# Hybrid decoder step: part of the dense experts' first product moved into the choice of experts

### What does this kernel compute?

```
def one(xb):
    q = (xb @ w_q).reshape(blk, PEER_HEADS, 2, PEER_KDIM // 2)
    s = jnp.einsum('thcd,hcnd->thcn', q, sub_keys)
    s1, i1 = lax.top_k(s[:, :, 0], PEER_TOPK)
    s2, i2 = lax.top_k(s[:, :, 1], PEER_TOPK)
    cand = (s1[..., :, None] + s2[..., None, :]).reshape(blk, PEER_HEADS, PEER_TOPK * PEER_TOPK)
    sc, ci = lax.top_k(cand, PEER_TOPK)
    e1 = jnp.take_along_axis(i1, ci // PEER_TOPK, axis=-1)
    e2 = jnp.take_along_axis(i2, ci % PEER_TOPK, axis=-1)
    eidx = e1 * N_KEYS + e2
    g = jax.nn.softmax(sc, axis=-1)
    act = jax.nn.gelu(jnp.einsum('td,thkd->thk', xb, u_tab[eidx]))
    return jnp.einsum('thk,thkd->td', g * act, v_tab[eidx])
```

### What does the change do?

In each layer the first product and the gelu of chunks 0 to 27 are done inside the choice, by `ahead(count)`: 8 chunks behind the queries of the third tile, 4 behind the scores of `slot 0`, 12 between the gates of chunks 0 to 15, 4 behind the last scores. Their U chunks (512 KB each) land in two buffers by turns, one in `hn` (the decode tile) and one in `gain`. The results wait in the half of `G` that the gates of the second range fill later. When the choice is over, one VectorE instruction multiplies all 28 results by their gates, and the dense loop of these chunks has gates and `second` alone, with no U load, no `first`, no gelu and no multiplication per chunk. The V loads of the first two chunks start as before. The remaining 100 chunks are done as before, and the gathered rows are consumed one by one as before. Some one-hot buffers move to other places.

```diff
--- before.py
+++ after.py
@@ -74,6 +74,8 @@
 DP = DEC * PH
 DK = DEC * SEL // P
 DG = 2 * DK // GRP
+AHEAD = 28
+UCHUNKS = (NCH - AHEAD) // CB
 
 
 
@@ -333,10 +335,10 @@
             return v.rearrange("p (a b c) -> p a b c", a=shape[0], b=shape[1])
         return v.rearrange("p (a b c d) -> p a b c d", a=shape[0], b=shape[1], c=shape[2])
 
-    e2o0 = [halves(8192 + i * OT * P // 2, OT // 2, P, 2) for i in range(2)]
-    e1o0 = [halves(8192 + 1024 + i * 384, 3, OT // 2, CH, 2) for i in range(2)]
-    hit0 = [halves(off, OT // 2, CH, 2) for off in (8192 + 1792, 10240)]
-    pairs0 = area[:, 8192 + 1920:8192 + 2048].bitcast(BF16).rearrange("p (a b) -> p a b", b=2)
+    e2o0 = [halves(18432 + i * OT * P // 2, OT // 2, P, 2) for i in range(2)]
+    e1o0 = [halves(18432 + 1024 + i * 384, 3, OT // 2, CH, 2) for i in range(2)]
+    hit0 = [halves(off, OT // 2, CH, 2) for off in (18432 + 1792, 15360)]
+    pairs0 = area[:, 18432 + 1920:18432 + 2048].bitcast(BF16).rearrange("p (a b) -> p a b", b=2)
 
     eB = area[:, 28808:28808 + 640].bitcast(BF16).rearrange("p (a b) -> p a b", a=5)
     cfT = at(28808 + 640, P)
@@ -363,6 +365,8 @@
     cT = at(25600, 2, DT * P)
     ring = [at(30488 + i * D, D) for i in range(6)] + [hn[:, i, :] for i in range(2)]
     xrep = gain[:, :]
+    acts = G[1][:, 0:AHEAD, :]
+    uahead = [hn[:, TILES, :].rearrange("p (k c) -> p k c", k=KD), gain[:, :].rearrange("p (k c) -> p k c", k=KD)]
 
     ps = [ctx.enter_context(nc.psum_tensor(f"ps{i}", [P, 512], F32)) for i in range(8)]
 
@@ -437,6 +441,7 @@
     u_landed = [sem(f"u_landed{i}") for i in range(4)]
     v_landed = [sem(f"v_landed{i}") for i in range(2)]
     first_done = sem("first_done")
+    ahead_landed = [sem(f"ahead_landed{i}") for i in range(2)]
     gelu_done = sem("gelu_done")
     coefs_ready = sem("coefs_ready")
     second_done = sem("second_done")
@@ -456,7 +461,7 @@
 
     A_Q = 2 * (TILES + 1) + TILES + 1 + DEC
     A_QB = 2 * (TILES + 1) + 3 * (TILES + 1) + 2 * 2 * RB + 2 * TILES + DEC + 1
-    A_PEER = 2 * (TILES + 1) + PH + 1 + HC // 4 * (2 * TILES - 1) + DT + 2
+    A_PEER = 2 * (TILES + 1) + PH + 1 + HC // 4 * (2 * TILES - 1) + DT + 2 + AHEAD
     A_CG = A_QB + 2 * HEADS + 2 * HEADS * TILES + 4 * RB + A_PEER + 2 * (TILES + 1) + 2 * KD
     A_BG = A_CG + 2 * KD
 
@@ -516,15 +521,41 @@
             sp.wait_ge(scalar_dmas, 16 * (8 + 2 * l))
             for j in range(4):
                 sp.dma_start(wqs[j], ins[f"wq{l}"][j]).then_inc(wq_landed, 16)
+            table_u, table_v = ins[f"peer_ut{l}"], ins[f"peer_v{l}"]
+            for n in range(AHEAD):
+                if n == 0:
+                    sp.wait_ge(dec_rows_spread, l + 1)
+                elif n == 1:
+                    sp.wait_ge(dots_ready, l * (GT + 1) + 1)
+                else:
+                    sp.wait_ge(gelu_done, l * NCH + n + 1)
+                sp.dma_start(uahead[n % 2], table_u[n * P:(n + 1) * P, :, :]).then_inc(ahead_landed[n % 2], 16)
+
+            def u_chunk(first_row, c, used):
+                wait_apart(sp, go, first_done, used)
+                sp.dma_start(us[c], table_u[bass.ds(first_row, P), :, :]).then_inc(u_landed[c], 16)
+
+            def v_chunk(first_row, c, used):
+                wait_apart(sp, go, second_done, used)
+                sp.dma_start(vs[c % 2], table_v[bass.ds(first_row, P), :]).then_inc(v_landed[c % 2], 16)
+
             sp.wait_ge(scores_ready, (l + 1) * (TILES + 1))
-            with sp.Fori(0, NCH // CB) as j:
+            for n in range(2):
+                v_chunk(n * P, n, l * NCH + n + 1)
+            sp.wait_ge(gates_in_psum, l * NCH + CH + 2)
+            for n in range(AHEAD, AHEAD + 2):
+                u_chunk(n * P, n % CB, l * NCH + n + 1)
+            for n in range(2, AHEAD):
+                v_chunk(n * P, n % CB, l * NCH + n + 1)
+            with sp.Fori(0, UCHUNKS - 1) as j:
                 for c in range(CB):
-                    wait_apart(sp, go, first_done, j * CB + (l * NCH + c + 1))
-                    sp.dma_start(us[c], ins[f"peer_ut{l}"][bass.ds(j * (CB * P) + c * P, P), :, :])\
-                        .then_inc(u_landed[c], 16)
-                    wait_apart(sp, go, second_done, j * CB + (l * NCH + c + 1))
-                    sp.dma_start(vs[c % 2], ins[f"peer_v{l}"][bass.ds(j * (CB * P) + c * P, P), :])\
-                        .then_inc(v_landed[c % 2], 16)
+                    n = AHEAD + c
+                    u_chunk(j * (CB * P) + (n + 2) * P, (c + 2) % CB, j * CB + (l * NCH + n + 3))
+                    v_chunk(j * (CB * P) + n * P, c, j * CB + (l * NCH + n + 1))
+            for n in range(NCH - CB, NCH):
+                if n + 2 < NCH:
+                    u_chunk((n + 2) * P, (n + 2) % CB, l * NCH + n + 3)
+                v_chunk(n * P, n % CB, l * NCH + n + 1)
 
         tables(0)
         sp.wait_ge(peer_done, 1)
@@ -856,6 +887,19 @@
                                       e1[c % 2][:, part, i // 2, :, i % 2], start=(part == 0), stop=(part == 2))
                 m.then_inc(gates_in_psum, 1)
 
+            begun = [0]
+
+            def ahead(count):
+
+                for n in range(begun[0], begun[0] + count):
+                    pe.wait_ge(ahead_landed[n % 2], 16 * (l * AHEAD // 2 + n // 2 + 1))
+                    b = abank()
+                    for k in range(KD):
+                        m = pe.matmul(b[:, 0:DT * P], uahead[n % 2][:, k, :], hT[:, k, 0:DT * P],
+                                      start=(k == 0), stop=(k == KD - 1))
+                    m.then_inc(act_bank_full, 1)
+                begun[0] += count
+
             last_queries()
             got = na[0]
             pe.wait_ge(act_bank_free, got)
@@ -884,6 +928,7 @@
             q2 = queries(2)
             pe.wait_ge(act_bank_full, na[0])
             pe.sem_inc(queried, 1)
+            ahead(8)
 
             pe.wait_ge(dec_coefs_ready, l + 1)
             b0, b1 = vbank(), vbank()
@@ -896,18 +941,22 @@
             pe.wait_ge(rows_free, (l * GROUPS + DG + 2) * GRP)
             pe.sem_inc(dve_bank_full, 2)
             scores(0, q1)
+            ahead(4)
             turn(0)
             pe.wait_ge(dve_bank_free, nv[0])
             for n in range(CH // 2):
                 gates(l * NCH + n, n, e2o0, e1o0)
+                if n % 4:
+                    ahead(1)
             scores(1, q2)
+            ahead(4)
             turn(1)
             for n in range(CH // 2, CH):
                 gates(l * NCH + n, n, e2o0, e1o0)
             def first(n, c):
 
                 wait_apart(pe, go, gelu_done, n + 1)
-                wait_apart(pe, go, u_landed[c], (n - c) * 4 + 16)
+                wait_apart(pe, go, u_landed[c], (n - c) * 4 + (16 - 4 * (l + 1) * AHEAD))
                 for k in range(KD):
                     m = pe.matmul(ps[c % 2][:, 0:DT * P], us[c][:, k, :], hT[:, k, 0:DT * P],
                                   start=(k == 0), stop=(k == KD - 1))
@@ -926,7 +975,23 @@
             pe.wait_ge(chosen, (l + 1) * (TILES + 2))
             for i in range(4):
                 pe.matmul(ps[2 + i][:, :], ones[:, :], cT[:, :, :], start=True, stop=False, skip_group_check=True)
-            first(l * NCH, 0)
+            pe.sem_inc(first_done, AHEAD)
+            pe.wait_ge(coefs_ready, l * NCH + AHEAD + 2)
+
+            def second_ahead(n):
+
+                pe.wait_ge(v_landed[n % 2], 16 * (l * NCH // 2 + n // 2 + 1))
+                for t in range(DT):
+                    for h in range(2):
+                        m = pe.matmul(ps[2 + 2 * t + h][:, :], G[0][:, n, t * P:(t + 1) * P],
+                                      vs[n % 2][:, h * 512:(h + 1) * 512], start=False, stop=False, skip_group_check=True)
+                m.then_inc(second_done, 1)
+
+            for n in range(AHEAD):
+                if n == AHEAD - 1:
+                    first(l * NCH + AHEAD, 0)
+                gates(l * NCH + n + CH, n % CB, e2oh, e1oh)
+                second_ahead(n)
 
             def chunks(j, r, more=True):
                 for c in range(CB):
@@ -937,7 +1002,8 @@
                         gates(n + CH, c, e2oh, e1oh)
                     second(n, c)
 
-            for r in range(RANGES):
+            chunks(CH // CB - 1, 0)
+            for r in range(1, RANGES):
                 with pe.Fori(0, CH // CB - (r == RANGES - 1)) as j:
                     chunks(j, r)
             chunks(CH // CB - 1, RANGES - 1, more=False)
@@ -1163,6 +1229,17 @@
                 act.copy(G[:, :, bass.ds(tok, OT)],
                          ps[6 + c % 2][:, 0:OT * CH].rearrange("p (t e) -> p e t", t=OT)).then_inc(gates_in_sbuf, 1)
 
+            begun = [0]
+
+            def ahead(count):
+
+                for n in range(begun[0], begun[0] + count):
+                    b = take()
+                    step(act.activation(acts[:, n, :], b[:, 0:DT * P], ACT.Gelu_apprx_tanh))
+                    act.sem_inc(act_bank_free, 1)
+                    act.sem_inc(gelu_done, 1)
```

(50 more changed lines are left out.)

### Where does the old version spend its time?

One profiled execution on the slowest core, in us unless ns is written; L12 is line 12 of the kernel. 1 busy time (PEld: TensorE's weight loads), 2 busy tenths in 40 slices (PEclk: granted clock), 3 DMA queues, 4 the chain that ended last, 5 costly groups with the idle time before them and its releaser, 6 DMA issues.

```text
span 3818.8 us, 57228 instructions
## 1 busy us (share of the span) xinstructions
PE 3186.9 (83%) x17422; PEld 2041.2 (53%) x17422; DVE 2681.0 (70%) x5879; ACT 404.1 (11%) x955; POOL 1683.9 (44%) x1447
## 2 busy tenths in 40 slices
PE   7948885897289999999989899893599998999997
PEld 3532122385256656656655686692356665566554
DVE  3887765367977788887766512389877788877777
ACT  1111112011111100000000100111111100000000
POOL 1446661011046655566566200010266556666674
PEclk9969997998599999999999999995699999999999
DMA  4678883412069999999999626321299999999998
GB/s 142 227 244 323 290 300 128 105 56 78 29 263 368 365 361 364 366 366 359 353 372 406 255 85 48 115 90 62 95 380 368 365 365 362 364 378 366 393 410 330
DMA packets 299184, 1021.21 MB, mean 267 GB/s; under 512 B 57805, under 2 KB 58229, under 8 KB 295870
## 3 DMA queue, kind: packets, MB, share of 16 engines
q0 software_dynamic: 188928, 687.95, 48.8%
q1 hardware_dynamic: 84928, 324.07, 22.1%
q10 hardware_dynamic: 25214, 7.72, 2.3%
HBM read 1013.90 MB, written 5.72 MB: 267 GB/s over the span
## 4 chain that ended last, share of the span: by engine, by line
PE 52%; DMA 24%; DVE 16%; issue 4%; SPq 2%; ACT 1%; DVEq 0%; POOL 0%; ACTq 0%
DMA area<-peer_ut_in 21%; PE ps L912 15%; PE ps L921 13%; PE ps L653 5%; PE ps L816 5%; PE ps L665 4%; PE ps L738 4%; DMA area<-cache_k_in,area 3%; PE ps L855 2%; DVE area L1337 2%; DVE area L1345 2%; PE ps L828 2%; DVE area L1644 1%; SPq L526 1%; DVE hn L1753 1%
## 5 line engine op out<-in xcount | busy, mean ns | idle before, releaser
L912 PE MATMUL ps<-hT,area 128*128 128x256 f32 x4096 | 968.4, 391 | 181.4 <-DMA area<-peer_ut_in 180.8
L912 PEld LDWEIGHTS ps<-hT,area 128*128 128x128 f32 x4096 | 784.6, 195 | 458.8 <-issue 356.4
L571 POOL DMA_INDIRECT area<-peer_u_in,area x396 | 529.9, 1338 | 1004.2 <-DVE area L1749 540.9
L921 PE MATMUL ps<-area 128*128 128x512 f32 x2048 | 937.2, 600 | 0.0
L571 POOL DMA_INDIRECT area<-peer_v_in,area x396 | 503.6, 1272 | 423.8 <-DVEq L1755 251.3
L921 PEld LDWEIGHTS ps<-area 128*128 128x128 f32 x2048 | 374.0, 190 | 372.7 <-issue 369.4
L1749 DVE CUSTOM_DVE_ANT_0 area<-area,hn 128x1024 f32<-128x1024 f32 x384 | 450.5, 1223 | 4.7
L1737 DVE TENSOR_TENSOR area<-area 128x256 f32<-128x256 f32 x256 | 109.3, 427 | 366.8 <-ACT area L1200 324.0
L855 PE MATMUL ps<-area 128*128 128x32 bf16 x6144 | 196.3, 179 | 163.0 <-DVE area L1644 163.0
L855 PEld LDWEIGHTS ps<-area 128*128 128x128 bf16 x6144 | 189.8, 99 | 197.6 <-issue 170.5
L653 PE MATMUL ps<-area,hT 128*128 128x512 f32 (+1 forms) x560 | 249.4, 606 | 43.4 <-DVEq L1507 36.8
(11 more groups left out here) (261 smaller groups left out, 3053.4 us busy)
## 6 DMA issues: line engine op xcount, KB each, us to landing
area<-peer_ut_in SPq DMA_DIRECT2D x256, 512.0 KB, 7.6
area<-peer_v_in SPq DMA_DIRECT2D x256, 512.0 KB
area<-wq_in SPq DMA_DIRECT2D x8, 2048.0 KB, 19.3
area<-w_in_c_in SPq DMA_DIRECT2D x6, 2048.0 KB, 7.8
area<-w_in_a_in SPq DMA_DIRECT2D x5, 2048.0 KB, 10.7
area<-peer_u_in,area POOLq DMA_INDIRECT x396, 7.2
area<-peer_v_in,area POOLq DMA_INDIRECT x396, 7.1
area<-w_out_a_in SPq DMA_DIRECT2D x2, 2048.0 KB, 10.6
```

The source lines that it names most:

```text
L571: pool.indirect_dma_start(ring[r], None, ins[what + str(l)], bass.IndirectOffsetOnAxis(ap=idx[:, i:i + 1], axis=0)).then_inc(rows_landed[r ...
L912: m = pe.matmul(ps[c % 2][:, 0:DT * P], us[c][:, k, :], hT[:, k, 0:DT * P], start=(k == 0), stop=(k == KD - 1))
L921: m = pe.matmul(ps[2 + 2 * t + h][:, :], cT[:, c % 2, t * P:(t + 1) * P], vs[c % 2][:, h * 512:(h + 1) * 512], start=False, stop=False, sk ...
```

### How long did it take before?

| | before |
|---|---|
| median of 3 runs | 3832.16 us (3819.06 to 3836.79) |
| profiled execution | 3820.58 us, span 3818.8 us |
| mean granted TensorE clock | 0.926 |
| busy: TensorE, VectorE, ScalarE, GpSimd | 83%, 70%, 11%, 44% |
| DMA moved | 1021.21 MB, mean 267 GB/s |

### What was expected?

It took DMA to bound the early dense loop, with VectorE next, and TensorE's chain to bound a stretch of the choice. Per layer +52 - 41 = +11 us, both layers +22 us: 3854 us, 8 times in 10 between 3800 and 3892 us.

### Did it help?

The kernel now needs 1.5% less time.

The changed kernel takes 3770.03 us (3764.67 to 3775.95) against 3825.72 us, a ratio of 0.9852 with a 95% interval of 0.9820 to 0.9884: 56 us faster. The prediction was 3854 us, slower, with a range from 3800 us; the time lies outside of it on the other side.

The account below looks back on a forecast made before the run.

Parts of the forecast that it names:

- DMA is the limit, share 0.97 at 371 GB/s: Early in the dense loop, memory loads set the pace: 8.6 us a chunk, moving 3.15 MB.
- +31 us for eight chunks ahead of the next tile's scores: In the choice, between the queries and the product before those scores, TensorE's chain has no gap: +31 us a layer.
- +16 us for four ahead of the exponentials: In the choice, four chunks on ScalarE delay exponentials for which VectorE already waits 5 us: +16 us a layer.
- 5 us of stalls for the rest: In the choice, the other sixteen chunks mostly hide while VectorE is 97% and TensorE 29% busy: 5 us a layer.
- the estimate of 3.9 us a chunk with two buffers held: In the choice, sixteen matmuls take 3.47 us; emptying and reloading two buffers probably makes it 3.9 us a chunk.
- 7.25 us a chunk: Dense loop without U loads: 7.1 us for 2.62 MB at the same rate, taken as 7.25 us a chunk.
- 6.5 us of VectorE's time a chunk: Dense loop: VectorE, 77% busy, less the 0.43 us multiplication, needs about 6.5 us and is the next limit.
- 3 were predicted: At the dense loop's start, about 3 us more would be returned per layer.
- 52 and 41: Per layer: 52 us paid in the choice, 41 us returned by the loop and its start, +11 us in sum.
- the prediction's sum was 22 us: Whole kernel: +11 us a layer makes both layers 22 us slower.
- The prediction's way to the other side: Light chunks at 6.4 us return 62 us a layer, choice costs 42 us: near 3792 us; faster by over 0.5%: 0.22.

### Why was the prediction wrong?

**The main cause.** The change made the kernel 56 us faster because it issues the loads of the U table earlier, not because it moves a product into the choice of experts. With the new order alone, and no product moved, the kernel took 3708.75 us, 116 us less than before (ratio 0.9688, 0.9652 to 0.9724). With the product moved and the old order kept it took 3851.70 us, slower than before (ratio 1.0062, 1.0040 to 1.0085). The change as made took 3770.03 us: beside the new order, the moved product costs 61 us.

**The step that failed first: a term was missing from the sum.** The prediction counted what the moved product costs and returns, and put the other 100 chunks of a layer at no change. The diff also lets SyncE issue `U(n+2)`, the U load of chunk n+2, ahead of `V(n)`, where the old code issued `U(n+1)` behind `V(n)`, and so behind the wait of `V(n)` for the second product of chunk n-2. Before, a U load took 7.6 us from issue to landing (the page's median) and TensorE's work from that second product to the first product that needs the load is 3.45 + 0.59 + 3.54 = 7.6 us (a first product, the gates, a second product), so the load and its issue did not fit. On the page of the kernel before this stood as 180.8 us of TensorE's idle time before the first product (L912), released by the U load; it is 0.0 in the changed kernel and 0.0 with the order alone, and back at 151.9 us with the product moved and the old order kept. One chunk of lead instead of two gave the same time (3706.52 us).

**The step behind it: "DMA is the limit, share 0.97 at 371 GB/s".** It was not. With the new order alone, all 128 chunks still loading U, a stretch of the first range (chunks 0 to 31; 1175 to 1275 us) ran at 410 GB/s where it had run at 357, and four chunks took 31 us instead of 34.3. In the third range (chunks 64 to 95) the limit was then TensorE, at a granted clock of 1.00: its chain has no gap, and its work of four chunks is 30.3 us. So a share of 0.97 did not mean that the DMA engines moved as much as they can. The Trainium skill, "Perfetto Trace Analysis", section Identifying the Most-Contended Engine, tells to judge DMA by its use of the memory's rate instead of by occupancy, as sixteen engines make occupancy misleading. That occupancy misleads, this case's rows show: 0.97 at 371 and 1.03 at 410 GB/s. The same skill's "DMA: Bandwidth & Descriptors", section Bandwidth, has 425 GB/s for one core alone at 16 MB; the 410 GB/s here lie beneath it, the 371 GB/s further. The prediction named "the limit" from a share, while the chain of waits and the idle column named a load that was issued too late.

**What the moved product costs in the choice: right in kind, 8 us a layer too small.** The prediction said +31 us for eight chunks ahead of the next tile's scores, +16 us for four ahead of the exponentials, and 5 us of stalls for the rest. VectorE's waits in layer 0's choice, kernel after (us in total, times, longest; L1707 takes the exponentials, and was L1614 before, with 5.0 us in one wait):

```profile
DVE area L1707 <- ACT area L1217: 65.2, 2, 51.2
```

The longest, 51.2 - 5.0 = 46.2 us, answers to the 31 + 16 = 47 predicted. The other, 65.2 - 51.2 = 14.0 us, is the four chunks behind the last scores, ahead of the next exponentials: the prediction allowed 5 us for them and the twelve between the gates together. Those twelve cost VectorE no wait (it was busy 50.08 of 52 us from 977 to 1029 us), but they filled TensorE, so that the last scores began at 1029.24 us only. In all the waits come to 60 us in layer 0 and 59 in layer 1, against 52, and they are the same with the old order of loads (65.2 us in total in layer 0). The chain of waits of the changed kernel, in layer 0, shows the two stretches. L898 is the moved first product, L938 the decode product that stood next before, L868 the scores. The first of the eight chunks starts at 899.38 us, and the first of the four at 948.87 us:

```profile
899.38 3.71 PE ps L898 x16
903.64 3.59 DMA hn<-peer_ut_in
907.27 7.19 PE ps L898 x32
...
930.92 13.84 PE ps L938 x32
945.06 3.81 PE ps L868 x32
948.87 3.47 PE ps L898 x16
952.88 3.49 DMA hn<-peer_ut_in
956.41 7.21 PE ps L898 x32
```

Eight took 930.92 - 899.38 = 31.5 us, the estimate of 3.9 us a chunk with two buffers held (a chunk is a matmul group of 3.5 us and at times a load of 3.5 us that isn't covered).

**What the loop returns without U: mis-sized.** The prediction took 7.25 us a chunk, since it took 371 GB/s for a ceiling. It was 26.0 / 4 = 6.5 us, at 402 GB/s with VectorE busy 94% of the time. The prediction's 6.5 us of VectorE's time a chunk, on which 7.25 us leaned, doesn't come out of its own figures: 77% of 8.6 us, less 0.43, is 6.2 us, and 94% of the measured 6.5 us is 6.1 us. The single multiplication of all 28 results took 7.6 us and stood in no term; the wait of 12.2 us for the first chunk's gelu, which VectorE had at the loop's start before, is gone in return, and so the first gathered row came 4 us sooner after the choice, where 3 were predicted. In layer 0 the loop began 59 us later in the changed kernel and 57.5 us were given back by the end of the first range, where the prediction had 52 and 41. These two errors cancel in part, by luck: with the old order the moved product cost 27 us between the medians (15 to 33 us by the interval), where the prediction's sum was 22 us, and that kernel's 3851.70 us is near the 3854 us predicted for the whole change. The prediction's way to the other side had 6.4 us a chunk, which is near the 6.5 measured, but only 42 us a layer for the choice; it too left out the order of the loads, so its 3792 us is no better founded for being nearer.

**Why the two parts do not add.** Alone they come to -116 and +27 us, which would be -89; together they gave -56. A chunk without U saves 34.3 - 26.0 = 8.3 us in four against the old order, but only 31.0 - 26.0 = 5.0 us against the new, while the choice pays the same 60 us. Over seven groups of four in two layers that is 14 x 3.3 = 46 us less by estimate, against some 33 us measured; the rest is not accounted for. The place fits: beside the two kernels with the new order and no product moved, the changed kernel is 22 and 26 us later at the end of layer 0's first range, loses 30 and 32 us more up to the same point of layer 1, and at most 1 us in any other stretch. The second range doesn't enter: four of its chunks take 34.4 to 34.8 us in all five kernels (35 to 37 us now and then with the old order). There VectorE goes from one multiply-add of a gathered row to the next, in the chain of waits of the changed kernel.

### What carries over to other kernels?

Read every hunk of a diff that touches a queue's order, also where its text is about something else, and price it from the idle column: 180 us released by one load is a load issued too late, and the question is what stands ahead of it in its queue. Where two streams of loads are issued in program order by one engine, the one with fewer buffers can hold back the other; here a lead of one step cost nothing and was worth 3%. A DMA share near 1 does not show that DMA is the limit: look for what the idle engine waited for, and for how late that was issued. Work moved into a stage costs little where it stands behind what that stage's slowest engine waits for: twelve of these chunks stood ahead of it and cost 45 to 46 us a layer, four more cost 14 us, and the twelve between the gates cost VectorE no wait.

### What did the runs show of the hardware?

- The share of busy DMA engines read 0.95 to 0.98 at 357 to 374 GB/s and 1.02 to 1.03 at 402 to 410 GB/s, with the same kinds of load. The higher rate held for 250 us of the third range (1640 to 1890 us: 409 GB/s in the changed kernel, 410 with the order alone) with loads and gathers mixed, on one core alone.
- A 512 KB load of U landed in 3.5 to 3.6 us (median) in the choice, at 127 GB/s or less, and in the loop in 7.6 us in the kernel before and 8.6 us in the changed kernel and with the order alone. With the new order it takes longer to land and the kernel is faster, because TensorE no longer waits for it (0.0 us).
- TensorE's granted clock was 0.57 in a stretch of the choice in which it was busy 29% of the time (before), and 1.00, the 2.4 GHz level, in one in which it was busy 94% (after). In the second stretch the moved product's sixteen matmuls took 3.55 us.
